# The calls of five instruction queues in a new order, in a Fourier and attention layer on eight cores

**Profile.** The page is one execution under the profiler, slowest core; times in us unless marked ns, Lnnn a source line. Parts: engine busy times, 40 slices in busy tenths (PEclk is TensorE's granted clock), DMA queues, the critical chain, the costliest instruction groups (busy, mean ns, idle before and its releaser), DMA issues.

```text
span 321.6 us, 3538 instructions; the slowest of 8 cores (313.9 to 321.6 us)
## 1 busy us (share of the span) xinstructions
PE 281.4 (88%) x1341; PEld 185.6 (58%) x1341; DVE 195.9 (61%) x244; ACT 124.5 (39%) x197; POOL 130.6 (41%) x75
## 2 busy tenths in 40 slices
PE   0579989989956997885999999999999999999990
PEld 0227858878744852874877788444443445546770
DVE  1011000458959999999586746576768567576664
ACT  2002003692598914246122204615453533833111
POOL 0000000149164952597300203966763864867000
PEclk9999999999997899799699999999999999999998
DMA  7999999999989510323695200904007643000003
GB/s 189 314 342 336 333 353 343 302 334 337 337 308 300 182 65 0 125 73 130 192 305 223 66 2 8 364 22 126 4 0 255 205 130 130 2 0 0 0 10 123
DMA packets 12164, 55.25 MB, mean 172 GB/s; under 512 B 1099, under 2 KB 1523, under 8 KB 10868
## 3 DMA queue, kind: packets, MB, share of 16 engines
q1 hardware_dynamic: 11060, 50.83, 47.6%
q0 software_dynamic: 1088, 4.19, 4.0%
HBM read 53.97 MB, written 1.05 MB: 171 GB/s over the span
## 4 chain that ended last, share of the span: by engine, by line
PE 53%; DMA 13%; DVE 12%; issue 9%; POOL 4%; ACT 4%; SPq 2%; DVEq 0%; POOLq 0%
PE bank_pair L1446 10%; DMA xf<-in_x_fold 8%; PE bank_pair L1300 7%; PE bank_pair L1433 7%; DMA xt<-in_x_t 6%; PE bank_pair L1434 5%; PE bank_pair L1822 5%; PE bank_pair L81 3%; PE bank_pair L82 3%; PE bank_pair L83 3%; PE bank_pair L1387 3%; ACT square L602 3%; PE bank_pair L1339 2%; POOL keys L475 1%; DVE gate_acc L1782 1%
## 5 line engine op out<-in xcount | busy, mean ns | idle before, releaser
L1829 DVE TENSOR_REDUCE chunk_max<-bank_pair 128x2 f32<-128x1024 f32 (+1 forms) x40 | 44.7, 1117 | 29.6 <-PE bank_pair L1822 29.5
L1300 PE MATMUL bank_pair<-w_kvs,xt 128*128 128x256 f32 x256 | 57.1, 381 | 1.6 <-DMA xt<-in_x_t 1.5
L313 POOL TENSOR_TENSOR prob_sum<-prob_sum,prob 128x1024 f32<-128x1024 f32 x20 | 49.5, 2475 | 14.4 <-DVE prob_sum L313 11.6
L1300 PEld LDWEIGHTS bank_pair<-w_kvs,xt 128*128 128x128 f32 x256 | 48.1, 190 | 10.8 <-DMA xt<-in_x_t 3.9
L720 ACT ACTIVATE prob<-bank_pair 128x1024 f32<-128x1024 f32 x36 | 36.5, 1025 | 43.4 <-PE bank_pair L1434 43.4
L466 POOL TENSOR_TENSOR rstd<-stat_eps,minus_half 128x4 f32<-128x4 f32 x5 | 6.8, 1359 | 77.3 <-ACT stat_eps L606 77.3
L1446 PE MATMUL bank_pair<-prob,v 128*64 128x512 f32 x144 | 37.3, 613 | 0.0
L504 POOL TENSOR_TENSOR w_lo<-w_raw,w_hi 128x1024 fp32r<-128x1024 f32 x8 | 20.7, 2593 | 34.6 <-ACT w_hi L664 34.6
L1433 PE MATMUL bank_pair<-q_hilo,keys 128*128 128x512 f32 x72 | 32.4, 450 | 0.0
L1434 PE MATMUL bank_pair<-q_negm,keys 65*128 65x512 f32 x72 | 28.5, 396 | 0.0
L602 ACT ACTIVATE square<-xf 128x1024 bf16<-128x1024 f32 x20 | 20.9, 1045 | 15.3 <-DMA xf<-in_x_fold 15.3
(11 more groups left out here) (157 smaller groups left out, 517.9 us busy)
## 6 DMA issues: line engine op xcount, KB each, us to landing
xf<-in_x_fold SPq DMA_DIRECT2D x5, 2048.0 KB, 20.4
xt<-in_x_t SPq DMA_DIRECT2D x18, 512.0 KB, 17.2
w_mod<-in_w_mod SPq DMA_DIRECT2D x8, 1024.0 KB, 13.9
w_raw<-in_w_gates SPq DMA_DIRECT2D x8, 512.0 KB, 4.1
w_gate<-in_w_mod SPq DMA_DIRECT2D x8, 512.0 KB, 5.6
w_o<-in_w_o SPq DMA_DIRECT2D x2, 2048.0 KB, 11.3
w_o_hi<-in_w_o POOLq DMA_DIRECT2D x4, 1024.0 KB, 5.2
w_q<-in_w_query SPq DMA_DIRECT2D x1, 2048.0 KB, 16.9
```

What stands on the lines that cost most here:

```text
L313: return tensor.tensor_tensor(k.prob_sum[:], before, k.prob[(b * PAIRS + n) % PROBS][:], ALU.add)
L1300: last = nc.tensor.matmul(kv_tile(g)[:, e, :], k.xt[i % XT_SLOTS][:, c, :], weights[:, c, :], start=(c == 0), stop=(c == KD - 1))
L1829: nc.vector.reduce_max(k.chunk_max[:, e:QB // P:OT, kc], max_banks(k, MAX_CHUNKS[kc]), X_AXIS).then_inc(s.max_free, 1)
```

**Starting point.**

| | before |
|---|---|
| time, median of 3 runs | 336.01 us (335.92 to 336.98) |
| profiled execution, span of its slowest core | 321.6 us (the 8 cores: 313.9 to 321.6) |
| PE (TensorE matmul) busy | 281.4 us, 88% |
| DVE (VectorE) busy | 195.9 us, 61% |
| ACT (ScalarE) busy | 124.5 us, 39% |
| POOL (GpSimd) busy | 130.6 us, 41% |
| moved by DMA | 55.25 MB |

**Computes.**

```python
h  = rmsnorm(x, norm_g) * (1 + scale) + shift          # scale, shift, gate from silu(c) @ w_mod + b_mod
hc = rmsnorm(ctx, norm_g) * (1 + scale_c) + shift_c
k_ctx, v_ctx = heads of hc @ w_in[:, K0:GA0]            # 2 key heads of 64, keys RMS-normalised
p = h @ w_in                                            # q (8 heads), k, v, gate path, fourier path, its gate
q = rope(rmsnorm(q_heads, q_g)); k = rope(rmsnorm(k_heads, k_g))
attn = softmax(q k^T / 8 over 2048 + 256 keys) v        # grouped: 4 query heads to one key head
z = real(fft2(fourier path, over positions and the 128 channels of a group))
y = concat(attn * silu(ga), (z @ w_f per group) * silu(gf)) @ w_o
out = rmsnorm(x + gate * y, final_g)
```

**Modification.** The bodies of all calls stay as they are, with their operations, buffers and waits. Only the lists of calls of the five queues (SyncE, which issues most loads, GpSimd, ScalarE, VectorE, TensorE) are reordered. On SyncE the token rows come earlier among the transposed tiles. On VectorE `own_low` stands ahead of `fold_pairs(3)` and `fold_add(3)`. On TensorE `gate_in` begins between `queries(0)` and `queries(1)`, `scores` and `values` are issued in longer stretches of one kind, `total(3)` follows `values(3, 8)` directly, and `out_attended` of the first token tile precedes most of `out_fourier` of the second.

```diff
--- before.py
+++ after.py
@@ -399,64 +399,64 @@
 
         sp.dma_start(k.vec_rows[:], d["vectors"]).then_inc(s.vec_in, 16)
         sp.dma_start(k.table[:], d["table"]).then_inc(s.const, 16)
+        load_small()
+        load_mod(3)
         load_mod(0)
         load_mod(1)
         load_mod(2)
-        load_mod(3)
-        load_small()
         load_key_weights()
         load_xt(0)
         load_xt(1)
-        load_xt(2)
-        load_xt(3)
-        load_mod(4)
         load_mod(5)
         load_xt(4)
+        load_xt(2)
+        load_mod(4)
         load_mod(6)
+        load_mod(7)
+        load_rows(0)
+        load_xt(3)
         load_xt(5)
-        load_mod(7)
         load_xt(6)
-        load_rows(0)
+        load_rows(1)
         load_xt(7)
         load_xt(8)
-        load_rows(1)
         load_xt(9)
+        load_rope()
         load_xt(10)
+        load_rows(2)
+        load_xt(12)
         load_xt(11)
-        load_rope()
-        load_xt(12)
+        load_rows(3)
         load_xt(13)
-        load_rows(2)
+        load_xt(15)
         load_xt(14)
-        load_rows(3)
-        load_xt(15)
         load_xt(16)
         load_rows(4)
         load_xt(17)
...
@@ -572,19 +574,17 @@
         pool_add(1, 7)
         pool_add(2, 1)
         pool_add(2, 2)
+        normalise(0)
         pool_add(2, 3)
-        load_out_high(0)
         pool_add(2, 5)
-        normalise(0)
         pool_add(2, 6)
         pool_add(2, 7)
-        load_out_high(1)
         pool_add(3, 1)
+        normalise(1)
         pool_add(3, 2)
         pool_add(3, 3)
-        normalise(1)
+        normalise(2)
         pool_add(3, 5)
-        normalise(2)
         pool_add(3, 6)
         pool_add(3, 7)
         normalise(3)
...
@@ -1102,145 +1102,145 @@
                                                   ALU.add, ALU.mult)
         last.then_inc(s.scaled, 1)
         dve.wait_ge(s.scaled, 1)
+        scale_query_gain()
         key_weights()
-        scale_query_gain()
         shift_columns()
+        evacuate(0)
         fold_pairs(0)
-        fold_add(0)
-        evacuate(0)
         head_sums(0)
         fold_pairs(1)
+        fold_add(0)
         key_rotate(0)
         evacuate(1)
         head_sums(1)
+        key_low(0)
+        key_rotate(1)
         fold_add(1)
-        key_rotate(1)
-        key_low(0)
+        key_low(1)
         evacuate(2)
+        head_sums(2)
         fold_pairs(2)
-        head_sums(2)
+        key_rotate(2)
         fold_add(2)
-        key_rotate(2)
-        key_low(1)
         evacuate(FT)
         head_sums(FT)
-        fold_pairs(3)
-        fold_add(3)
+        key_low(2)
         key_rotate(FT)
         own_low()
+        fold_pairs(3)
+        query_sums(0)
         evacuate(3)
-        query_sums(0)
-        head_sums(3)
         query_rotate(0)
-        key_low(2)
+        fold_add(3)
         query_sums(1)
...
         fold_sum(2)
-        w_o_low(0)
-        invert(1, 0)
-        w_o_low(1)
+        invert(1, 1)
         add_halves(2)
-        invert(1, 1)
-        w_o_low(2)
-        dve_add(3, 4)
         invert(2, 0)
         invert(2, 1)
+        dve_add(3, 4)
         attended_gate(0)
-        add_halves(3)
         dve_add(3, 8)
         fold_sum(3)
         w_o_low(3)
         attended_low(0)
         invert(3, 0)
+        add_halves(3)
         invert(3, 1)
         attended_gate(1)
         attended_low(1)
...
@@ -1492,282 +1492,282 @@
         nc.tensor.transpose(vec_ps, k.vec_rows[:], k.ident[0:5 * KD, 0:5 * KD]).then_inc(s.vec, 1)
         pe.wait_ge(s.cond, 1)
         pe.wait_ge(s.vec_c, 1)
+        channel_product()
         mod_rows(1)
         mod_columns(1)
-        channel_product()
         keys_values(0, 0)
         keys_values(0, 1)
         keys_values(1, 0)
-        keys_values(1, 1)
         keys_values(2, 0)
         mod_rows(0)
+        mod_columns(0)
+        bias_rows()
+        bias_broadcast()
+        keys_values(1, 1)
         keys_values(2, 1)
-        mod_columns(0)
         keys_values(3, 0)
-        bias_rows()
         keys_values(3, 1)
-        bias_broadcast()
         keys_values(4, 0)
         keys_values(4, 1)
         keys_values(5, 0)
+        key_transpose(0)
+        keys_values(6, 0)
         keys_values(5, 1)
-        keys_values(6, 0)
+        key_transpose(1)
+        own_transpose(0)
+        own_transpose(1)
         keys_values(6, 1)
-        key_transpose(0)
         keys_values(7, 0)
-        own_transpose(0)
-        keys_values(7, 1)
-        own_transpose(1)
-        key_transpose(1)
         own_transpose(2)
         own_transpose(3)
+        keys_values(7, 1)
         keys_values(CTX_G, 0)
         keys_values(CTX_G, 1)
+        key_transpose(2)
         queries(0)
-        key_transpose(2)
-        queries(1)
         gate_in(0, 0)
         gate_in(0, 1)
+        queries(1)
+        query_transpose(0)
+        gate_in(1, 0)
+        gate_in(1, 1)
+        max_scores(nc, k, s, pe, 0, 0)
         gate_in(0, 2)
         gate_in(0, 3)
-        gate_in(1, 0)
-        gate_in(1, 1)
+        query_transpose(1)
+        key_transpose(FT)
         gate_in(1, 2)
-        query_transpose(0)
         gate_in(1, 3)
-        key_transpose(FT)
+        max_scores(nc, k, s, pe, 0, 1)
         gate_in(2, 0)
         gate_in(2, 1)
+        max_scores(nc, k, s, pe, 0, 2)
+        gate_in(3, 0)
...
+        max_broadcast(nc, k, s, pe, 2)
         scores(1, 6, 1)
         scores(1, 7, 0)
+        max_scores(nc, k, s, pe, 3, 0)
         scores(1, 7, 1)
-        values(1, 1)
-        max_scores(nc, k, s, pe, 2, 9)
         total(0)
+        scores(1, 8, 0)
+        scores(2, 0, 0)
+        scores(1, 8, 1)
+        scores(2, 0, 1)
+        max_scores(nc, k, s, pe, 3, 1)
         values(1, 2)
-        max_broadcast(nc, k, s, pe, 2)
         values(1, 3)
-        max_scores(nc, k, s, pe, 3, 0)
-        scores(1, 8, 0)
-        scores(1, 8, 1)
-        scores(2, 0, 0)
-        max_scores(nc, k, s, pe, 3, 1)
         values(1, 4)
-        scores(2, 0, 1)
+        max_scores(nc, k, s, pe, 3, 2)
         scores(2, 1, 0)
-        max_scores(nc, k, s, pe, 3, 2)
+        scores(2, 2, 0)
+        scores(2, 1, 1)
+        scores(2, 2, 1)
+        max_scores(nc, k, s, pe, 3, 3)
         values(1, 5)
-        scores(2, 1, 1)
         values(1, 6)
-        values(1, 7)
-        max_scores(nc, k, s, pe, 3, 3)
-        scores(2, 2, 0)
-        scores(2, 2, 1)
-        values(1, 8)
-        values(2, 0)
         max_scores(nc, k, s, pe, 3, 4)
         scores(2, 3, 0)
         scores(2, 3, 1)
+        scores(2, 4, 0)
         max_scores(nc, k, s, pe, 3, 5)
-        scores(2, 4, 0)
-        values(2, 1)
         scores(2, 4, 1)
         scores(2, 5, 0)
+        scores(2, 5, 1)
         max_scores(nc, k, s, pe, 3, 6)
-        scores(2, 5, 1)
-        total(1)
+        values(1, 7)
+        values(1, 8)
+        values(2, 0)
+        values(2, 1)
+        values(2, 2)
+        values(2, 3)
+        max_scores(nc, k, s, pe, 3, 7)
         scores(2, 6, 0)
         scores(2, 6, 1)
-        values(2, 2)
-        max_scores(nc, k, s, pe, 3, 7)
+        total(1)
         scores(2, 7, 0)
+        max_scores(nc, k, s, pe, 3, 8)
...
         values(2, 8)
         scores(3, 0, 0)
         scores(3, 0, 1)
         scores(3, 1, 0)
+        scores(3, 1, 1)
         gate_broadcast()
-        scores(3, 1, 1)
         scores(3, 2, 0)
         scores(3, 2, 1)
+        scores(3, 3, 0)
+        scores(3, 3, 1)
+        total(2)
+        scores(3, 4, 0)
+        scores(3, 5, 0)
+        scores(3, 4, 1)
+        scores(3, 5, 1)
         values(3, 0)
         values(3, 1)
-        scores(3, 3, 0)
-        scores(3, 3, 1)
-        scores(3, 4, 0)
-        scores(3, 4, 1)
-        values(3, 2)
-        scores(3, 5, 0)
-        scores(3, 5, 1)
         out_fourier(0, 4)
+        scores(3, 6, 0)
+        scores(3, 7, 0)
+        scores(3, 6, 1)
+        scores(3, 7, 1)
         out_fourier(0, 5)
-        scores(3, 6, 0)
-        scores(3, 6, 1)
-        scores(3, 7, 0)
-        values(3, 3)
-        total(2)
-        values(3, 4)
-        scores(3, 7, 1)
-        values(3, 5)
-        out_fourier(0, 6)
         scores(3, 8, 0)
         scores(3, 8, 1)
+        values(3, 2)
+        values(3, 3)
+        values(3, 4)
+        values(3, 5)
         values(3, 6)
         values(3, 7)
         values(3, 8)
+        total(3)
+        out_fourier(0, 6)
         out_fourier(0, 7)
+        out_attended(0, 0, 0)
+        out_attended(0, 1, 0)
+        out_attended(0, 1, 1)
+        out_attended(0, 0, 1)
         out_fourier(1, 4)
+        out_attended(0, 0, 2)
+        out_attended(0, 0, 3)
+        out_attended(0, 1, 2)
+        out_attended(0, 1, 3)
         out_fourier(1, 5)
         out_fourier(1, 6)
-        total(3)
         out_fourier(1, 7)
-        out_attended(0, 0, 0)
-        out_attended(0, 0, 1)
-        out_attended(0, 0, 2)
-        out_attended(0, 1, 0)
-        out_attended(0, 1, 1)
```

(87 more changed lines are left out.)

226 lines of the change are left out of this document (104 added, 122 removed).

**Forecast.** Limits in turn: loads to about 100 us, VectorE from 115 to 150 us, TensorE from about 180 us. Terms 2 + 4 + 1.5 - 2 = 5.5 us gained, giving 330.5 us, range 326.5 to 335.

**Effect.** Run time went up by 1.1%.

The new order is slower by about 1%: 339.58 us (median of 4 runs, 338.71 to 340.79) against 336.39 us (335.92 to 336.98), ratio 1.0109 with a 95% interval of [1.0071, 1.0148]. Taken once more in the last experiment it was 338.29 against 328.18 us, ratio 1.0213 [1.015, 1.0277].

What follows compares the result with a forecast made beforehand.

Steps and rivals of the forecast that it cites:

- Loads to 100 us: First stage, up to about 100 us: stays as it is, since the same bytes move; 0 us.
- enough loads stay queued ahead of each wait: First stage: reason, beside the same bytes moving, why the new load order should change nothing; 0 us.
- the loads set the pace of this stage: Up to about 100 us loads are the limit: DMA share 0.96 at 329 GB/s from 64 to 100 us.
- The wait for h_lo: Second stage, VectorE-bound: own_low ahead of a fold_add ends TensorE's 3.15 us wait; 2 us of it gained.
- Fewer switches between kinds of products: Third stage, from about 180 us: some 34 fewer switches, each about 0.1 to 0.14 us; about 4 us gained.
- The tail: Kernel end: first token tile finishes before the second, so its VectorE work no longer queues ahead; about 1.5 us gained.
- Scores that outrun ScalarE: Third stage: scores in longer runs outrun ScalarE with only two pairs of banks; about 2 us lost.
- nearly always busy: Third stage: from about 180 us on TensorE itself is the limit, with hardly any idle time.
- The rival: Reading raised after the result, not in the prediction: the 0.81 clock is what the new order brings; no chance given.

Runs made afterwards that it cites:

- the last experiment: The new order with no edit, again on eight cores beside the kernel before on the same chip: 338.29 us against 328.18 us, ratio 1.0213.

**Why the prediction was wrong.**

The forecast was 330.5 us, 5.5 us faster; the kernel took 339.58 us, 3.2 us slower than before, above the range of 326.5 to 335. The terms of the sum, one by one:

- **Loads to 100 us, forecast 0.** Wrong, and the largest miss. With like clocks, on eight cores, TensorE's first product of the queries moved from 111.3 to 112.2 us (four cores of the old order at a granted clock of 0.81) to 115.5 to 120.1 us (eight of the new). A load of the token rows, which waits for an addition on VectorE, was issued at 96.5 instead of 89.5 us, and the loads fell to 251 GB/s from 80 to 100 us, where the old order had 300 to 324 GB/s on its cores at the same clock. So the step "enough loads stay queued ahead of each wait" failed. But that load is not the whole of it. On two cores the addition put back alone closed the gap in the loads and made the kernel over 4 us slower (337.1 for 332.7 us, at a clock of 0.93 or more): TensorE then waited 8.0 us for the rotated keys, for 6.2. The step that the loads set the pace of this stage failed too: at the clock of 0.81 TensorE was busy 35.8 to 36.0 of 36 us from 64 to 100 us in both orders, and the new one came to that stretch with 250 to 270 products done for 285 to 287.
- **The wait for h_lo, forecast 2 us gained.** In the new order's profile the wait of 3.15 us is gone. But it was also absent on the old order's four cores at the clock of 0.81, where TensorE idled only 0.9 to 1.2 us between the first product of the queries and the first scores; there was nothing to gain. The new order idles 2.9 to 4.1 us there, and the stage takes 92.4 to 93.5 us for 86.2 to 86.8; some 3 us of it are row maxima that were done later before. At a high clock four of five cores of the new order still waited 1.4 to 2.2 us for h_lo. The step that failed is the counting of one wait that ends, without the next ones and without what a lower clock does to it.
- **Fewer switches between kinds of products, forecast 4 us gained.** Right in size, and the saving lies where it was forecast. Where the clock was 1.00 throughout, in the new order with four preparations of the output weights moved later, the 144 products into values, in 10 stretches for 29, were busy 33.1 us for 37.3, 4.2 us less. The time was given to waits: from the first scores to the last matmul that core had 5.8 us of idle TensorE, the old order 0.2.
- **The tail, forecast 1.5 us gained.** Nearly right: from the last matmul to the end 7.2 to 7.4 us, for 8.2 to 9.6.
- **Scores that outrun ScalarE, forecast 2 us lost.** It was another engine. The cost named there, probabilities coming late, is not what the traces show; it was the row maximum on VectorE, which the forecast did not look at, since it took TensorE to be "nearly always busy" from 180 us on and that to stay so. From the first scores on the new order idles 4.4 to 6.2 us, all but about 1 us of it for row maxima; the old order idles 0.2 us at most.

The main cause of the outcome is the work ahead of attention. In the new order's profile the first scores begin at 208.9 to 213.6 us, and at 197.9 to 198.4 us on the cores of the old order at the same clock of 0.81. That is 11 to 15 us; 4 to 8 of them are there when the queries begin, and 6 to 7 come between the queries and the first scores. Which calls make them was not settled. The addition put back alone made the kernel slower. With the whole first part of the lists put back, on two cores, the queries began at 108.1 and 110.0 us, where they had begun at 113.7 and 117.1, but TensorE then waited 6.3 us for h_lo and as long for the rotated queries, and nothing was won. How the 3.2 us between the two timed medians come out of a difference so much larger also stays open: the old order took 336 us when it was timed and 325.8 us when its cores at 0.81 were profiled, and no profile caught one of its longer executions; two sets of runs of the old kernel alone differed by 3.8 us in their medians.

The second cause is shown by experiment, and it takes the gain of the attention part. VectorE's list now has two preparations of the output weights ahead of a row maximum that TensorE waits for. The weights come late (landing 11.9 us after issue, 5.2 before). On the slowest core VectorE waits 2.15 us for them and works 6.44 us on both preparations; TensorE idles 4.41 us in one piece, and is then granted 0.54 of its clock in the mean of 14 us (0.50 from 236 to 248 us). That core needs 120.0 us from the first scores to the last matmul. The other seven, with waits of at most 2.0 us, need 115.4 to 117.1 us, and the old order's cores at the same clock 116.6 or 116.7. With these two preparations and the two behind them moved to later places the kernel went, at a clock of 0.93 or more, from 337.1 to 332.0 us in one pair of runs on two cores, and from 336.7 to 328.1 us in another; on eight cores from 332.5 and 333.0 us, in two executions, to 328.4 us in one, on another chip. But where cores had the lower clock, as all did in the runs of the result, nothing was seen of it on eight cores: 339.26 us for 339.58 and 338.29, and 336.7 us for the median slowed core in both kernels.

The two preparations take 6.44 us together, 3.2 us each, with GpSimd at its additions until 233.96 us; the two behind them, from 236.10 us on with GpSimd idle, take 2.34 us together. That the additions are what makes the first two slow is the author's reading; no run took them away, and the wait of 2.15 us for the transfer counts in the same stall.

The rival, that the slower time is only TensorE's clock, falls. On all eight cores the new order ran about 162 us at a granted clock of 0.81 in the profiled execution. But the old order, profiled again, had a 159 us stretch of it on four cores, and those ended at 323.4 to 323.9 us, the other four at 319.0 to 321.4, while the new order's cores with it ended at 331.8 to 338.9 us. And the new order took 332.7 us on two cores in the nine executions with both cores at 0.93 or more (median), where the old took 321.6 and 328.5 us; on eight cores the median core at 0.93 or more took 325.5 us for 320.2, and the median slowed core 336.7 for 326.2 (331.8 for the old order on the chip of the two-core runs). So the order itself costs some 4 to 11 us. Whether it also makes the low clock more frequent is open: all 32 cores of its first four executions had a mean clock under 0.905, but only 14 of 64 in eight later ones, when the old order had 32 of 80 such cores.

**What to carry to other kernels.**

Before a call of preparation goes ahead of a reduction that TensorE waits for, look up when its data lands in the new order and how long TensorE can go on without that reduction; here the slack was under 5 us and the two calls needed 8.6. A gap cost twice here, once as idle time and once as the clock after it (4.41 us, then 14 us at 0.54; on two cores 5.02 us, then 14 us at 0.57), so preparations go singly behind the reductions. A wait read from a profile at a high clock may be no wait at a lower one (here 3.15 us for h_lo at a clock of 0.95 from 115 to 150 us, and none on four cores at 0.81): compare the stages of cores at like clocks before a term is put down for it. And before comparing two pages, hold each profiled span against its own kernel's timed runs: 321.6 against 336 us was a sign that the page showed an execution unlike the timed ones.

**What the runs showed of the hardware that was not expected.**

- A stretch at a granted clock of 0.81 (0.8125) that lasted 159 us from 54 us on, or 162 us from 63 us on. In the old order's profile it took the cores 2 and 3 of one die and 6 and 7 of the other, while the other two of each die stayed at 0.96 to 0.97. There core 2 ended 2.5 us behind core 1 (323.6 and 321.1 us), but executions of the old order with cores at a mean clock of 0.82 to 0.90 also came at 333 to 343 us. It does not take a whole die. Nor does a mean clock of 0.89 to 0.90 need more than two running cores: two of four executions of the old order on two cores had it on both, as cores with the stretch have, and ended at 335.85 and 338.72 us; but these were not profiled. What starts the stretch stays open.
- Products after a gap. After 4.41 us without work TensorE was granted 0.54 on average over 14 us, with 36 products in them. After a gap of 0.46 us, with the preparations moved later, it stayed at 1.00, with 124 products in 30 us. Gaps of a length between these had a lower clock behind them too: on core 1 of the same profile as the 4.41 us, waits of 1.88 and 1.84 us that ended at 234.28 and 238.70 us were followed by 0.50 from 240 to 246 us.
